# A two-layer decoder step: key products tile by tile at the boundary of the layers, two weight blocks asked for during the V phase

### Which function is being tuned?

```python
# PEER, for a chunk of rows xb
act = gelu(einsum('thkd,td->thk', u[idx], xb))
out = einsum('thk,thkd->td', g * act, v[idx])
...
x = layer_norm(ALPHA * x + out)           # end of layer 0
...
z = x @ w_in                              # layer 1: FoX projections
q = z[..., :D_MODEL]
k = z[..., D_MODEL:2 * D_MODEL]
v = z[..., 2 * D_MODEL:3 * D_MODEL]
logf = log_sigmoid(z[..., 3 * D_MODEL:] + b_f)
```

### What does the change do?

The transposes, copies and key products at the boundary go tile by tile: tile 0's transposes come ahead of the `y` transposes, its copies ahead of tile 1's residual, its two key products ahead of tile 1's transposes; then tile 1, then tile 2. In the V phase ScalarE, after tile 0's standard deviation, asks for the first two weight blocks, each when `v_rows_used` shows that the part of `act` under its place has been read (99 and 119 blocks). The places of `fox_w_in` begin 12 KB earlier. SyncE asks for the third block alone when the V phase has ended.

```diff
+WF_PLACE = 16 * 1024
 ... psum_plan
         for c in range(C):
             k.add(("v", layer, c), 8)
+        if layer == 0:
+            xt(2, 8, [0])
         for i in range(1, NT):
             for hf in range(2):
                 k.add(("y", layer, i, hf), 8)
 ...
-    xt(2, 8)
-    for hf in range(2):
-        for i in range(NT):
+    for i in range(NT):
+        if i:
+            xt(2, 8, [i])
+        for hf in range(2):
             k.add(("kn", i, hf), 8)
 ...
-    WF = place("fox_w_in", [128, 3, C, 512], cell=[RB0 + 4 * 3 * D])
+    WF = place("fox_w_in", [128, 3, C, 512], cell=[RB0])
 ... SyncE
         computed(sp, ("v", 0, C - 1))
-        for blk in WF_BLOCKS[:3]:
-            load_wf(blk)
+        load_wf(WF_BLOCKS[2])
 ... TensorE
             v_part(layer)
+            if layer == 0:
+                x_transposes(2, [0])
 ...
-        x_transposes(2)
-        x_transposed(2)
-        for hf in range(2):
-            for i in range(NT):
+        for i in range(NT):
+            if i:
+                x_transposes(2, [i])
+            x_transposed(2, [i])
+            for hf in range(2):
                 rows_product("kn", i, hf)
 ... ScalarE
             std(2 * layer + 1, 0)
+            if layer == 0:
+                for n, blk in enumerate(WF_BLOCKS[:2]):
+                    act.wait_ge(v_rows_used, -(-(RB0 - RA0 + (n + 1) * WF_PLACE) // (4 * TD)))
+                    act.dma_start(WF[:, n, :, :], a["fox_w_in"][0].rearrange("(c p) n -> p c n", p=128)[:, :, blk * 512:blk * 512 + 512]).then_inc(wf_loaded[blk], 16)
 ...
             for i in range(1, NT):
+                if layer == 0:
+                    x_transposed(2, [i - 1])
                 std(2 * layer + 1, i)
 
         experts(0)
-        x_transposed(2)
+        x_transposed(2, [NT - 1])
 ... VectorE
-            residual("y", layer, range(1, NT), 2 * layer + 1)
+            for i in range(1, NT):
+                if layer == 0:
+                    x_transposed(2, [i - 1])
+                residual("y", layer, [i], 2 * layer + 1)
 ...
-        x_transposed(2)
-        for hf in range(2):
-            for i in range(NT):
+        x_transposed(2, [NT - 1])
+        for i in range(NT):
+            for hf in range(2):
                 kn_out(i, hf)
```

### Where does the old version spend its time?

The page is one execution under the profiler, slowest core; times in us unless marked ns, Lnnn a source line. Parts: engine busy times, 40 slices in busy tenths (PEclk is TensorE's granted clock), DMA queues, the critical chain, the costliest instruction groups (busy, mean ns, idle before and its releaser), DMA issues. The chain is left out here.

```text
span 2162.8 us, 30991 instructions
## 1 busy us (share of the span) xinstructions
PE 2091.4 (97%) x11955; PEld 1889.9 (87%) x11955; DVE 1281.0 (59%) x2951; ACT 515.0 (24%) x1489; POOL 645.0 (30%) x592
## 2 busy tenths in 40 slices
PE   7889999999999999998998999999999999999996
PEld 5549999999999999998354554999999999999996
DVE  1537597938996555552103334668885997554456
ACT  1501111139990000000011220111116993000000
POOL 3000243433534333420002200023343565333331
PEclk9999999999999999999998899999999999999998
DMA  7050598988899999994334325059998999999995
GB/s 224 38 219 1 212 374 317 373 301 313 312 317 389 409 409 408 409 358 173 115 127 162 137 79 214 1 202 385 366 373 330 341 335 381 409 409 409 409 409 228
DMA packets 180388, 615.06 MB, mean 284 GB/s; under 512 B 19861, under 2 KB 21909, under 8 KB 179985
## 3 DMA queue, kind: packets, MB, share of 16 engines
q1 hardware_dynamic: 101392, 327.75, 39.6%
q0 software_dynamic: 78848, 285.31, 34.9%
HBM read 608.77 MB, written 4.22 MB: 283 GB/s over the span
## 5 line engine op out<-in xcount | busy, mean ns | idle before, releaser
L831 PE MATMUL bank<-x_transposed,expert_rows 128*128 128x208 f32 (+1 forms) x4096 | 708.0, 333 | 0.0
L860 PE MATMUL bank<-act,expert_rows 128*128 128x208 f32 (+1 forms) x4096 | 693.8, 333 | 3.0 <-DVE act L1573 2.9
L860 PEld LDWEIGHTS bank<-act,expert_rows 128*128 128x128 f32 x4096 | 692.8, 190 | 3.9 <-DVE act L1573 3.2
L831 PEld LDWEIGHTS bank<-x_transposed,expert_rows 128*128 128x128 f32 x4096 | 689.8, 190 | 0.2 <-issue 0.2
L650 POOL DMA_INDIRECT gathered_rows<-peer_u,gather_idx x256 | 343.7, 1343 | 840.2 <-DVE u_dot_x L1516 393.6
L1524 DVE SCALAR_TENSOR_TENSOR x_nat<-gathered_rows,gather_w,x_nat 128x1024 f32<-128x1024 f32 x256 | 328.9, 1285 | 299.8 <-DMA gathered_rows<-peer_v,gather_idx 299.1
L650 POOL DMA_INDIRECT gathered_rows<-peer_v,gather_idx x256 | 247.1, 965 | 378.6 <-DVE x_nat L1524 360.9
L1516 DVE CUSTOM_DVE_ANT_0 gathered_rows<-gathered_rows,x_nat 128x1024 f32<-128x1024 f32 x256 | 306.8, 1219 | 71.5 <-DMA gathered_rows<-peer_u,gather_idx 71.3
L1039 ACT ACTIVATE ln_std<-ln_mean_var 128x1 f32<-128x1 f32 (+2 forms) x12 | 2.4, 204 | 707.9 <-DVE ln_mean_var L1297 707.9
L1129 ACT ACTIVATE hot_b<-hot_b,slots_t 128x128 f32<-128x128 f32 x400 | 164.9, 482 | 3.3
L1115 ACT ACTIVATE act<-bank 128x208 f32<-128x208 f32 (+16 forms) x256 | 76.9, 303 | 363.4 <-PE bank L831 363.4
(11 more groups left out here) (247 smaller groups left out, 1365.8 us busy)
## 6 DMA issues: line engine op xcount, KB each, us to landing
expert_rows<-peer_u_t SPq DMA_DIRECT2D x256, 512.0 KB, 6.5
expert_rows<-peer_v SPq DMA_DIRECT2D x256, 512.0 KB, 8.1
peer_w_q<-peer_w_q SPq DMA_DIRECT2D x8, 2048.0 KB, 17.4
fox_w_in<-fox_w_in SPq DMA_DIRECT2D x6, 2048.0 KB, 7.9
rg_w_in<-rg_w_in SPq DMA_DIRECT2D x4, 2048.0 KB, 18.9
rg_w_out<-rg_w_out SPq DMA_DIRECT2D x1, 4096.0 KB, 12.7
gathered_rows<-peer_u,gather_idx POOLq DMA_INDIRECT x256, 7.8
gathered_rows<-peer_v,gather_idx POOLq DMA_INDIRECT x256, 11.1
```

Source lines behind the costliest of these rows:

```text
L831: last = pe.matmul(ps(name, 128, 0, TDS[layer]), lhsT=EXP[slot][:, c * 128:c * 128 + 128], rhs=XT[:, c, N0:N0 + TDS[layer]], start=c == 0, ...
L860: last = pe.matmul(ps(name, 128, 0, TDS[layer]), lhsT=EXP[slot][:, c * 128:c * 128 + 128], rhs=ACTS[:, b, 0:TDS[layer]], start=b == 0, sto ...
```

### How long did it take before?

| | |
|---|---|
| time, median of 3 runs | 2166.92 us (2166.36 to 2169.7) |
| profiled execution: its own time | 2164.58 us |
| profiled execution: span | 2162.8 us |
| busy, share of the span: TensorE, VectorE, ScalarE, GpSimd | 97%, 59%, 24%, 30% |
| mean granted clock of TensorE | 0.982 of full speed |
| bytes moved by DMA | 615.06 MB, mean 284 GB/s |
| last products of the V phase end (profiled execution) | 1014.6 us |
| key products `kn` end | 1075.0 us |

### What was predicted before the run?

TensorE was taken as the bound, idle at the boundary: 10.45 us of waits and about 3.5 us of clock give 14.0, less 2.5 added, 11.5 us net. Forecast 2155.5 us, range 2152 to 2161.

### What happened to the run time?

Run time went down by 0.74%.

The changed kernel took 2149.55 us, the median of 4 executions (2146.56 to 2155.03), against 2167.49 us before (4 executions, 2166.36 to 2169.7): a ratio of 0.9926, 95% interval 0.9914 to 0.9938. It is faster by 17.9 us at the medians, just outside the forecast range of 2152 to 2161 us. Two later sets of executions gave 0.9950 (0.9932 to 0.9968) and 0.9925 (0.9912 to 0.9939). The means of the three sets differ by 17.6, 12.0 and 15.8 us; taken together, the fifteen executions of the changed kernel have a mean of 2151.3 us and the 47 of the kernel before 2166.0: 14.7 us.

What follows compares the result with a forecast made beforehand.

Steps and rivals of the forecast that it cites:

- What bounds the boundary: Between last expert block and key products: TensorE's waits for two tiles' normalisations and a last copy, 10.45 us, delay everything following.
- where it said 2.5: Waits added at the boundary: about 0.9 us each for tiles 1 and 2, plus VectorE's late bank copy; 2.5 us together.
- What fills them: In the normalisation waits: tile 0's two key products, 13.74 us, cover normalisations of about 6.9 us each.
- The clock at the boundary: At the key products and late transposes: about 3.5 us that idling cost in clock comes back.
- The early blocks: Two weight blocks requested by ScalarE at about 965 and 990 us land in 7.9 us, before the last expert block ends.
- The strongest way to the other side: In the V phase: two blocks delay the expert ring 10.6 us; with a first-product stall, about 2168 us; slower had chance 0.03.
- the term behind the boundary: After the key products: nothing later eats the gain, since the same products release cache pages, stores and weights; no size given.
- The net gain: At the boundary: 14.0 us of waits and clock recovered, less 2.5 us of added waits, gives 11.5 us.

### Why the prediction missed its range although the boundary went as it said

**What bounds the boundary: right.** The prediction put TensorE's waits for the normalisations of tiles 1 and 2, 10.45 us with the last copy, on the path. After the change the waits left there are 0.90 and 1.34 us, 2.24 where it said 2.5, and the longer one ended, as it said, with VectorE's copy of a key product out of its bank.

**What fills them: right.** Tile 0's two products occupy 13.9 us, tile 1 is ready 7.8 us before TensorE comes to it and tile 2 7.1 us. Useful work had to move: ten products of no use in the waits of the kernel before left it at 2165.37 us (ratio 0.9997), and a wait of 5.99 us put back into the changed kernel lengthened its boundary by 8.3 us and its time by 8.1 (means) to 9.2 us (medians).

**The clock at the boundary: right in size.** About 3.5 us were to come back; TensorE's busy time at the boundary fell by 3.6 us. The granted clock there is 1.00 in place of 0.89, the three pairs of products take 13.90, 13.97 and 13.93 us in place of 43.16 together, and the late transposes 1.04 and 0.72 in place of 1.97 and 1.33. The Trainium skill says, in "TensorE: Matmul & The Clock Gate", section "HAM oscillation — how this bites in real kernels", that a wait that is long enough sends the clock down and the work behind it starts slow. The trace with the wait put back agrees: after 5.99 us of idling the granted clock was 0.55 over the next 4.7 us.

**The early blocks: needed, and free; their landing was mis-sized.** They took 12.8 us to land instead of 7.9, which cost nothing, since they were asked for at 965.3 and 990.0 us. The strongest way to the other side, a ring held up by 10.6 us, did not come about: the V phase took 354.7 us as before. The ring's loads landed in 3.8 us where they had needed 3.2. The Trainium skill, "DMA: Bandwidth & Descriptors", section "Issuing engines are not separate DMA queues", says that transfers asked for by different engines share the same 16 DMA engines and interleave, and these landing times agree. Without the early request, the order tile by tile alone took 2161.40 us, a gain of 4.6 us where the whole change gained 13.2 on that chip; without the order, the early request alone measured 1.8 us less, not distinguishable from nothing (ratio 0.9993, 0.9984 to 1.0002).

**The step that failed: the term behind the boundary, set to zero.** The net gain was forecast as 11.5 us, and the boundary gave 12.0 in each of six traces (60.0 to 48.0). But the prediction held everything behind it constant ("nothing later should eat it") and put the range around that. Its reason, that cache pages, stores and weights are released by the same products, speaks of waits; for the clock it gave none. Attention and the output product behind it took 174.2 us before (173.9 and 174.1 in two variants that keep the old order) and 168.2 to 175.8 in the six traces of the changed kernel, a mean of 171.7: 2.5 us less. In the two traces under 2148 us it is 168.2 and 168.3, at a granted clock of 0.92 in attention and 1.00 in the product, where the trace before shows 0.89 and 0.96. The spans of the six traces, 2149.5 us on average, are 13.3 under the one before: 12.0 and 2.5, and 0.1 in the stages ahead, less 1.3 in the experts of layer 1 and the end behind them.

The size of the miss is in part chance. Over all executions the means differ by 14.7 us (2166.0 of 47, 2151.3 of 15); those of the first set, from which the stated 2149.55 us comes, by 17.6, those of the two later sets by 12.0 and 15.8. Only one of the first four executions was traced, so what the others gained cannot be put down to stages.

**The main cause of the measured outcome** is therefore the overlap at the boundary: 12.0 of 14.7 us, from moving tile 0's and tile 1's products into the normalisations, with their weights there in time. Most of the rest is, as far as the traces show, a higher granted clock in attention and its output product in some executions. Why the changed kernel meets it, and how often, stays open: five of its six traces are below 173 us there, the one before and two of its order at 173.9 to 174.2, but the sixth is at 175.8, the kernel with the order alone has 172.5 too, on one chip the mean gain was the boundary's 12.0 us alone, and no run separated the cause.

### What carries over to other kernels?

Where a chain of normalisations keeps the matmul engine waiting tile by tile, a tile that is already finished should bring its own products into the gap, and it can only do so if its weights are resident before the gap begins; here the order alone gave 4.6 of 13.2 us on one chip, and the early request alone 1.8, not told apart from nothing, of 16.0 on another. Filling the gap with matmuls of no use gave 0.3 us at the boundary. A range should not be drawn round the changed stage alone: the same kernel's later stages differed by 7.6 us between traces.

### What did the runs show of the hardware?

The granted clock can fall with little idling: behind fillers at full clock, two waits of 1.51 and 1.25 us with 0.77 us of transposes between them were followed by 3 us at 0.50, while the changed kernel's waits of 0.90 and 1.34 us, each behind 13.9 us of products and one short group of transposes, left it at 1.00.

The spans of one and the same kernel follow the mean granted clock of the execution: the fifteen timed executions of the changed kernel run from 2158.0 us at 0.983 to 2143.1 us at 0.990.
